# Matmuls that nobody reads, half-wise sums and earlier diagonals in a decoder layer on eight cores

## Chip, cores and metric

The kernel runs on the 8 cores of one Trainium2 chip, which form two dies of four (cores 0 to 3 and 4 to 7). Each core works out 32 of the 256 tokens and reads all weights itself; the cores do not speak to each other. The metric is the device time in microseconds of the slowest core.

## The reference

One layer of a decoder with two attention branches, a product-key mixture of single-neuron experts (PEER) and a gated embedding at the end. Cut to what matters here:

```python
h = layer_norm(alpha * x + mix)                      # mix: both attention branches, gated, times w_out
# PEER: 8 heads, 16 experts each, out of 16384
q = (ht @ w_q).reshape(T, 8, 2, 128)
top_s, top_i = lax.top_k(einsum('thpd,hpnd->thpn', q, sub_keys), 16)
# sums of the two halves' scores, best 16 of 256 pairs: experts, and gates = softmax(best)
a = einsum('td,ted->te', xc, u_tab[experts])
w = gates * gelu(a)
peer = einsum('te,ted->td', w, v_tab[experts])
r = alpha * h + peer
ple = sigmoid(r @ w_ple_gate + b) * (p @ w_ple_proj)
out = layer_norm(r + ple)
```

All is float32.

## The kernel before

**Layout.** A core's 32 tokens are spread over 128 partitions: partition 32 c + t holds quarter c of token t's 1024 columns. A product with a 1024x1024 weight is made by `quartered`: for each of the 8 blocks of 128 input rows, four matmuls with a stationary block of 32 columns write four groups of 32 partitions, 256 columns each. Float32 matmuls show in the trace as two instructions each, so one such step is 8.

**Stages.** Projections, attention, the branches and w_out, the first norm (h), the routing (pwq, sub-keys, top 16), then the gather loop, then the end. SyncE's queue loads the weights in order of use; POOL's queue issues the gathers, and behind them the last five blocks of w_ple_gate and the four of w_ple_proj.

**Gather loop.** 128 partitions times 32 gathers. Gather g brings one expert row per partition, u and v, 2048 floats, into one of 8 slots `uv0` to `uv7` (lines 315 to 345). VectorE makes the dot product of u with h (line 896), ScalarE its gelu (line 679), VectorE a diagonal weight block (`diagonal`, line 888, one of 4 buffers), and TensorE four matmuls that add the weighted v to bank 7 (line 550). Their signal `values_done` frees the slot for gather g + 8. VectorE's order is written out by hand: wait for gather g's landing, dot product of g, then the diagonal of g - 1. The last two gathers (`LATE`) come in halves, u first, so that v of gather 31 lands last; POOL waits for values of gather 23 before it issues that one.

**End.** r = alpha h + bank 7 (line 903), two transposes of r (line 371), 8 steps with w_ple_gate (line 365, in order of landing), ScalarE's sigmoid (line 685) and its table load for the square root (line 686). The four w_ple_proj blocks (line 566) give two halves of 128 columns per group; each half is multiplied by the sigmoid and added to r (lines 912 and 914), which leaves a sum per partition, and ScalarE squares it (line 690). Two matmuls with `avg` add the sums of both halves over the partitions (line 573), two more the squares (line 577). Then come the variance's bias (917, 919), the centred product (922), ScalarE's root (694), its reciprocal (925), the last product (927) and the store.

Of the kernel before, what the change touches and what calls it, by code (L numbers as in the profile page):

```python
# [21 lines left out]
P = 128  # L22
# [6 lines left out]
DQ = D // Q  # L29
# [15 lines left out]
KP = PLE // P  # L45
EXPERTS = NK * NK
GATHERS = PH * TK // Q
SLOTS = 8
LATE = 2
EXPERTS_FROM = (0, TK // 2, TK)  # L50
# [2 lines left out]
HALVES = 2  # L53
# [193 lines left out]
def program(nc, io):  # L247
    m = memory(nc)
    ident = m["consts"][:, C_ID:C_ID + P]
# [9 lines left out]
    sums2, squares2, mean_neg, var_bias = small[:, 74:76], small[:, 76:78], small[:, 78:79], small[:, 79:80]  # L259
# [3 lines left out]
    with ExitStack() as ctx:  # L263
        ps = [ctx.enter_context(nc.psum_tensor(f"bank{b}", [P, 512], F32)) for b in range(8)]
        s = {n: ctx.enter_context(nc.semaphore(n)) for n in SIGNALS}
# [13 lines left out]
        def arrived(eng, name, k=0):  # L279

            steps = m[name].shape[1] // PIECES[name]
            if k % steps == 0:
                eng.wait_ge(loaded[name][k // steps], 16)
# [64 lines left out]
        def _(pe):  # L348
# [7 lines left out]
                                                m[name][:, k, :], start=(k == 0), stop=(k == KD - 1))  # L356
                last.then_inc(full, 1)

            def quartered(bank, at, cols, stationary, name, first=True, begin=0, steps=None):

                steps = m[name].shape[1] if steps is None else steps
                for k in range(steps):
                    arrived(pe, name, begin + k)
                    for c in range(Q):
                        last = nc.tensor.matmul(tile(bank, c, at, at + cols), stationary(k),  # L365
                                                m[name][:, begin + k, c * cols:(c + 1) * cols],
                                                start=(first and k == 0), stop=(k == steps - 1))
                return last

            def turn(bank, at, x, width=P):  # L370
# [3 lines left out]
            of = lambda x: lambda k: cut(m[x][:, k % KQ, :], k // KQ)  # L374


            for k in range(KD):
                arrived(pe, "head", k)
                for n in range(NT):
                    last = nc.tensor.matmul(ps[n][:, 0:CKR], m["xT"][:, k, n * P:(n + 1) * P], m["w_ckv"][:, k, :],  # L380
                                            start=(k == 0), stop=(k == KD - 1))
# [3 lines left out]
            for i in range(ROW_CHUNKS):  # L385
                nc.tensor.matmul(ps[4 + i][:, :], m["rows4"][:, R_SEL:R_SEL + P], m["rows4"][:, i * 512:(i + 1) * 512],  # L386
                                 start=True, stop=True).then_inc(s["rows_full"], 1)
# [5 lines left out]
            for k in range(KD):  # L393
                c, i = divmod(k, KQ)
                last = nc.tensor.matmul(tile(7, c, i * P, (i + 1) * P), own(k), ident, start=True, stop=True)
# [3 lines left out]
            for k in range(KK):  # L399
                for n in range(NT):  # L400
                    last = turn(0, (k * NT + n) * P, m["ckv"][:, n, k * P:(k + 1) * P])
            last.then_inc(s["ckvT_full"], 1)
            for n in range(NT):
                last = turn(1, n * P, m["ckv"][:, n, KVLORA:CKR], ROPE)
# [6 lines left out]
            for n in range(NT):  # L411
                pe.wait_ge(s["k_roped"], n + 1)
                for c in range(KW):
                    last = turn(2 + n, c * P, m["k"][:, n, c * P:(c + 1) * P])
# [16 lines left out]
            for c in range(KW):  # L431
                for k in range(KK):
                    last = nc.tensor.matmul(ps[c // 2][:, c % 2 * T:(c % 2 + 1) * T],  # L433
                                            m["w_kv_up"][:, k, c * P:(c + 1) * P], m["ckvT"][:, k, :],
                                            start=(k == 0), stop=(k == KK - 1))
# [3 lines left out]
            for n in range(NT):  # L439
                for k in range(KK):  # L440
                    last = nc.tensor.matmul(ps[2 + n][:, 0:W], m["ckvT"][:, k, n * P:(n + 1) * P],  # L441
                                            m["w_kv_up"][:, k, W:2 * W], start=(k == 0), stop=(k == KK - 1))
# [6 lines left out]
            for e in range(2):  # L449
                for c in range(Q):  # L450
                    last = nc.tensor.matmul(tile(4, c, e * T, (e + 1) * T), cut(m["qz"][:, e, :], c), m["kT"][:, c, :],
                                            start=True, stop=True)
# [7 lines left out]
            for e in range(2):  # L460
                last = turn(7, (1 + e) * P, m["qm"][:, P + e * ROPE:P + (e + 1) * ROPE], ROPE)
# [3 lines left out]
            for e in range(2):  # L465
                for c in range(Q):
                    nc.tensor.matmul(tile(5, c, e * T, (e + 1) * T), cut(m["qnz"][:, e, :], c), m["knT"][:, c, :],
                                     start=True, stop=False)
# [73 lines left out]
            for c in range(Q):  # L542
                nc.tensor.matmul(tile(4, c, 0, DQ), cut(ident, c), rows[:, R_PLE, :], start=True, stop=False)

            for g in range(GATHERS):
                pe.wait_ge(s["diag_ready"], g + 1)
                if g >= GATHERS - LATE:
                    pe.wait_ge(v_in[g - GATHERS + LATE], 16)
                for c in range(Q):
                    last = nc.tensor.matmul(tile(7, c, 0, DQ), m["w_diag"][:, g % WE, :],  # L550
                                            m[f"uv{g % SLOTS}"][:, D + c * DQ:D + (c + 1) * DQ],
                                            start=(g == 0), stop=(g == GATHERS - 1))
                last.then_inc(s["values_done"], 1)

            pe.wait_ge(s["r_ready"], 1)
            for i in range(KQ):
                turn((1, 5)[i], 0, m["r"][:, i * P:(i + 1) * P]).then_inc(s["rT_full"], 1)
            pe.wait_ge(s["rT_even"], 1)
            pe.wait_ge(s["rT_odd"], 1)
            quartered(4, 0, DQ, of("rT"), "w_ple_gate", first=False).then_inc(s["logits_full"], 1)  # L560

            for i in range(HALVES):
                for k in range(KP):
                    arrived(pe, "w_ple_proj", i * KP + k)
                    for c in range(Q):
                        last = nc.tensor.matmul(tile(PROJ_BANKS[i], c, 0, HC), pT[:, k, :],
                                                m["w_ple_proj"][:, i * KP + k, c * HC:(c + 1) * HC],
                                                start=(k == 0), stop=(k == KP - 1))
                last.then_inc(s["proj_full"], 1)

            for i in range(HALVES):
                pe.wait_ge(s["mean2_part"], i + 1)
                last = nc.tensor.matmul(ps[0][:, 0:1], m["avg"][:], sums2[:, i:i + 1], start=(i == 0), stop=(i == HALVES - 1))
            last.then_inc(s["mean2_full"], 1)
            for i in range(HALVES):
                pe.wait_ge(s["var2_part"], i + 1)
                last = nc.tensor.matmul(ps[3][:, 0:1], m["avg"][:], squares2[:, i:i + 1], start=(i == 0), stop=(i == HALVES - 1))
            last.then_inc(s["var2_full"], 1)

        @block.scalar  # L580
        def _(act):
# [115 lines left out]
        def _(dve):  # L697
# [185 lines left out]
            def diagonal(g):  # L883

                dve.wait_ge(s["gelu_ready"], g + 1)
                if g >= WE:
                    dve.wait_ge(s["values_done"], g - WE + 1)
                nc.vector.tensor_scalar(m["w_diag"][:, g % WE, :], tok, m["act_gelu"][:, g:g + 1], m["gates"][:, g:g + 1],  # L888
                                        ALU.mult, ALU.mult).then_inc(s["diag_ready"], 1)


            dve.wait_ge(s["hrep_ready"], 2)
            for g in range(GATHERS):
                dve.wait_ge(uv_in[g % SLOTS], 16 * (g // SLOTS + 1))
                u = m[f"uv{g % SLOTS}"][:, 0:D]
                nc.vector.scalar_tensor_tensor(out=u, in0=u, scalar=1.0, in1=m["h_rep"][:], op0=ALU.mult, op1=ALU.mult,  # L896
                                               accum_out=m["act"][:, g:g + 1]).then_inc(s["dot_ready"], 1)
                if g:
                    diagonal(g - 1)
            diagonal(GATHERS - 1)  # L900

# [126 lines left out]
```

## Time and profile before

| | us |
|---|---|
| median of 3 runs | 247.31 (247.15 to 247.43) |
| the profiled execution | 246.09 |
| its span, slowest core | 244.2 (the cores: 242.7 to 244.2) |
| PE busy | 146.2 (60%) |
| VectorE busy | 83.5 (34%) |
| ScalarE, POOL busy | 41.3, 41.0 |
| DMA | 78.88 MB, 323 GB/s on average |

The span runs from the first to the last instruction of a core; the device time has some 2 us around it. "Granted clock" is the share of TensorE's full 2.4 GHz that it was given in a stretch: 0.50 is the 1.2 GHz level, 1.00 the 2.4 GHz level. The DMA share is the mean busy share of the core's 16 DMA engines. "Idle before" is the time in which an engine had nothing to do before an instruction, with what ended it.

### The profile page before, as it was taken

Reading aid. Unit: us, or ns where it says so; the run is one execution under the profiler, and the core shown is the slowest. Engines: PE = TensorE matmul, PEld = TensorE weight load, DVE = VectorE, ACT = ScalarE, POOL = GpSimd, SP = SyncE. Lnnn points to the kernel's source line nnn. Section 1 sums busy time; section 2 is a strip of 40 time slices with the busy share of each in tenths; the row PEclk is TensorE's granted clock in tenths of the full one; section 3 lists DMA queues with packets and bytes.
Section 4 is the critical chain, followed back from the end, with each engine's and each line's share of the span. In section 5 each row is a group of like instructions: output and inputs, shape, how many; then the busy total and the mean of one; then the engine's idle time right before and its main releaser. Section 6 shows DMA issues by size and latency. Waiting matters only on the chain.

```text
span 244.2 us, 3041 instructions; the slowest of 8 cores (242.7 to 244.2 us)
## 1 busy us (share of the span) xinstructions
PE 146.2 (60%) x1253; PEld 66.5 (27%) x1253; DVE 83.5 (34%) x257; ACT 41.3 (17%) x111; POOL 41.0 (17%) x47
## 2 busy tenths in 40 slices
PE   0899999999978955765560073333333333325783
PEld 0663448447545521422130010000000000000233
DVE  1003004000311211107709884444444444447103
ACT  2014004103153430120030310000000000001131
POOL 0000000000000000000542044424333434840000
PEclk9997999999999885588555555555555555555575
DMA  7999999999999999999999999999999999999950
GB/s 231 281 330 352 338 348 357 347 338 343 341 326 331 333 352 334 339 346 352 328 347 326 341 329 334 353 331 331 349 334 352 345 342 345 339 315 328 329 180 21
DMA packets 10565, 78.88 MB, mean 323 GB/s; under 512 B 1204, under 2 KB 1332, under 8 KB 3252
## 3 DMA queue, kind: packets, MB, share of 16 engines
q1 hardware_dynamic: 4616, 41.47, 50.0%
q0 software_dynamic: 5936, 37.23, 44.8%
q8 instruction: 10, 0.16, 0.2%
q14 instruction: 3, 0.02, 0.1%
HBM read 78.56 MB, written 0.13 MB: 322 GB/s over the span
## 4 chain that ended last, share of the span: by engine, by line
DMA 47%; PE 35%; DVE 6%; issue 4%; POOL 4%; SPq 2%; ACT 2%; POOLq 0%; DVEq 0%; ACTq 0%
DMA uv<-uv_dram,expert 22%; DMA pwq<-pwq_dram 13%; PE bank L355 12%; DMA w_ple_proj<-w_ple_proj_dram 9%; PE bank L365 8%; PE bank L380 4%; DMA head<-head_dram 3%; POOL uv L320 2%; PE bank L550 2%; PE bank L371 2%; SPq L291 2%; PE bank L386 1%; PE bank L433 1%; PE bank L441 1%; DVE uv L896 1%
## 5 line engine op out<-in xcount | busy, mean ns | idle before, releaser
L550 PE MATMUL bank<-uv,w_diag 128*32 128x256 f32 x256 | 34.6, 634 | 65.1 <-DVE w_diag L888 64.6
L320 POOL DMA_INDIRECT uv<-uv_dram,expert x30 | 31.6, 1054 | 170.8 <-DVE expert L834 117.2
L896 DVE SCALAR_TENSOR_TENSOR uv<-uv,h_rep 128x1024 f32<-128x1024 f32 x32 | 39.2, 1226 | 40.7 <-DMA uv<-uv_dram,expert 40.1
L550 PEld LDWEIGHTS bank<-uv,w_diag 128*32 128x32 f32 x256 | 6.5, 140 | 93.2 <-DVE w_diag L888 91.9
L679 ACT ACTIVATE act_gelu<-act 128x1 f32<-128x1 f32 x32 | 6.5, 203 | 79.4 <-DVE uv L896 79.4
L365 PE MATMUL bank<-pwq,hT 128*32 128x256 f32 x128 | 11.8, 516 | 7.3 <-DMA pwq<-pwq_dram 5.2
L355 PE MATMUL bank<-w_k,head 128*128 128x512 f32 x32 | 15.7, 654 | 0.0
L380 PE MATMUL bank<-head 128*128 128x288 f32 x32 | 9.9, 476 | 7.2 <-DMA head<-head_dram 7.2
L355 PE MATMUL bank<-w_v,head 128*128 128x512 f32 x32 | 13.9, 592 | 0.0
L380 PEld LDWEIGHTS bank<-head 128*128 128x128 f32 x32 | 7.2, 229 | 9.4 <-DMA head<-head_dram 7.2
L888 DVE TENSOR_SCALAR w_diag<-consts,act_gelu,gates 128x32 f32<-128x32 f32 x32 | 9.6, 300 | 0.1
L355 PEld LDWEIGHTS bank<-w_k,head 128*128 128x128 f32 x32 | 6.6, 208 | 9.0 <-issue 9.0
L365 PEld LDWEIGHTS bank<-pwq,hT 128*32 128x32 f32 x128 | 4.3, 137 | 14.5 <-DMA pwq<-pwq_dram 7.5
L355 PEld LDWEIGHTS bank<-w_v,head 128*128 128x128 f32 x32 | 6.0, 190 | 7.2 <-issue 7.2
L365 PE MATMUL bank<-w_out,mergedT 128*32 128x256 f32 x64 | 5.5, 488 | 3.9 <-DMA w_out<-w_out_dram 3.5
L365 PE MATMUL bank<-w_gate,head 128*32 128x256 f32 x128 | 7.3, 380 | 0.0
L803 DVE MAX8 topv<-bank 128x8 f32<-128x128 f32 x4 | 1.0, 290 | 18.4 <-PE bank L535 18.4
L365 PE MATMUL bank<-w_ple_gate,rT 128*32 128x256 f32 x64 | 5.6, 515 | 0.8 <-ACT rT L583 0.4
L749 DVE RECIPROCAL small<-small 128x1 f32<-128x1 f32 x1 | 0.2, 164 | 17.1 <-ACT small L632 17.1
L320 POOL DMA_INDIRECT uv<-uv_dram,half_row x4 | 4.4, 1094 | 4.2 <-PE bank L550 3.7
L239 DVE TENSOR_TENSOR rope_tmp<-k,consts 128x128 f32<-128x128 f32 x2 | 0.6, 293 | 13.2 <-ACT k L583 13.1
L365 PEld LDWEIGHTS bank<-w_gate,head 128*32 128x32 f32 x128 | 4.1, 110 | 2.7 <-issue 0.2
(215 smaller groups left out, 163.0 us busy)
## 6 DMA issues: line engine op xcount, KB each, us to landing
w_gate<-w_gate_dram SPq DMA_DIRECT2D x2, 4096.0 KB, 38.1
pwq<-pwq_dram SPq DMA_DIRECT2D x8, 1024.0 KB, 24.9
w_br<-w_br_dram SPq DMA_DIRECT2D x2, 2048.0 KB, 22.2
w_out<-w_out_dram SPq DMA_DIRECT2D x4, 1024.0 KB, 19.4
w_ple_gate<-w_ple_gate_dram POOLq DMA_DIRECT2D x5, 512.0 KB, 19.9
head<-head_dram SPq DMA_DIRECT2D x2, 1088.0 KB, 8.1
w_k<-w_k_dram SPq DMA_DIRECT2D x2, 1024.0 KB, 13.8
w_q<-w_q_dram SPq DMA_DIRECT2D x1, 2048.0 KB, 20.8
```

Source lines behind the costliest of these rows:

```text
L291: sp.dma_start(m[name][:, k], io[name][:, k]).then_inc(loaded[name][i], 16)
L320: pool.indirect_dma_start(out=dst, out_offset=None, in_=table, in_offset=bass.IndirectOffsetOnAxis(ap=index, axis=0)).then_inc(arrived, 16)
L355: last = nc.tensor.matmul(ps[bank + n][:, 0:cols], m["xT"][:, k, n * P:(n + 1) * P], m[name][:, k, :], start=(k == 0), stop=(k == KD - 1))
L365: last = nc.tensor.matmul(tile(bank, c, at, at + cols), stationary(k), m[name][:, begin + k, c * cols:(c + 1) * cols], start=(first and k ...
L371: return nc.tensor.transpose(ps[bank][0:width, at:at + P], x, ident)
L380: last = nc.tensor.matmul(ps[n][:, 0:CKR], m["xT"][:, k, n * P:(n + 1) * P], m["w_ckv"][:, k, :], start=(k == 0), stop=(k == KD - 1))
L386: nc.tensor.matmul(ps[4 + i][:, :], m["rows4"][:, R_SEL:R_SEL + P], m["rows4"][:, i * 512:(i + 1) * 512], start=True, stop=True).then_inc( ...
L433: last = nc.tensor.matmul(ps[c // 2][:, c % 2 * T:(c % 2 + 1) * T], m["w_kv_up"][:, k, c * P:(c + 1) * P], m["ckvT"][:, k, :], start=(k == ...
L550: last = nc.tensor.matmul(tile(7, c, 0, DQ), m["w_diag"][:, g % WE, :], m[f"uv{g % SLOTS}"][:, D + c * DQ:D + (c + 1) * DQ], start=(g == 0 ...
L679: nc.scalar.activation(m["act_gelu"][:, g:g + 1], m["act"][:, g:g + 1], ACT.Gelu).then_inc(s["gelu_ready"], 1)
L888: nc.vector.tensor_scalar(m["w_diag"][:, g % WE, :], tok, m["act_gelu"][:, g:g + 1], m["gates"][:, g:g + 1], ALU.mult, ALU.mult).then_inc( ...
L896: nc.vector.scalar_tensor_tensor(out=u, in0=u, scalar=1.0, in1=m["h_rep"][:], op0=ALU.mult, op1=ALU.mult, accum_out=m["act"][:, g:g + 1]). ...
```

## The change

Four edits. TensorE gets matmuls whose result nobody reads (`keep_warm`: the identity times columns of `h_rep`, into a free part of bank 3): three of 256 columns after each of gathers 24 to 29, one of 256 columns between every two steps of w_ple_gate, one of 128 columns ahead of each block of w_ple_proj. The sums of the second norm are made half by half: mean and square of the first half, then mean and square of the second. From gather 8 on, VectorE makes the diagonal of g - 1 before it waits for gather g.

```diff
+WARM, WARM_FROM = 3, 24
-            def quartered(bank, at, cols, stationary, name, first=True, begin=0, steps=None):
+            def quartered(bank, at, cols, stationary, name, first=True, begin=0, steps=None, between=None):
...
+                    if between and k < steps - 1:
+                        between(k)
                 return last
...
+            def keep_warm(cols):
+                nc.tensor.matmul(ps[3][:, 256:256 + cols], ident, m["h_rep"][:, 0:cols], start=True, stop=True)
+
             for g in range(GATHERS):
...
                 last.then_inc(s["values_done"], 1)
+                if WARM_FROM <= g < GATHERS - 2:
+                    for _ in range(WARM):
+                        keep_warm(DQ)
...
-            quartered(4, 0, DQ, of("rT"), "w_ple_gate", first=False).then_inc(s["logits_full"], 1)
+            quartered(4, 0, DQ, of("rT"), "w_ple_gate", first=False, between=lambda k: keep_warm(DQ)).then_inc(s["logits_full"], 1)
 
             for i in range(HALVES):
                 for k in range(KP):
+                    keep_warm(P)
                     arrived(pe, "w_ple_proj", i * KP + k)
...
             for i in range(HALVES):
+                first, final = i == 0, i == HALVES - 1
                 pe.wait_ge(s["mean2_part"], i + 1)
-                last = nc.tensor.matmul(ps[0][:, 0:1], m["avg"][:], sums2[:, i:i + 1], start=(i == 0), stop=(i == HALVES - 1))
-            last.then_inc(s["mean2_full"], 1)
-            for i in range(HALVES):
+                mean = nc.tensor.matmul(ps[0][:, 0:1], m["avg"][:], sums2[:, i:i + 1], start=first, stop=final)
+                if final:
+                    mean.then_inc(s["mean2_full"], 1)
                 pe.wait_ge(s["var2_part"], i + 1)
-                last = nc.tensor.matmul(ps[3][:, 0:1], m["avg"][:], squares2[:, i:i + 1], start=(i == 0), stop=(i == HALVES - 1))
-            last.then_inc(s["var2_full"], 1)
+                square = nc.tensor.matmul(ps[3][:, 0:1], m["avg"][:], squares2[:, i:i + 1], start=first, stop=final)
+            square.then_inc(s["var2_full"], 1)
...
             for g in range(GATHERS):
+                if g >= SLOTS:
+                    diagonal(g - 1)
                 dve.wait_ge(uv_in[g % SLOTS], 16 * (g // SLOTS + 1))
...
-                if g:
+                if 0 < g < SLOTS:
                     diagonal(g - 1)
             diagonal(GATHERS - 1)
```

## Rows read from the trace of the kernel before

**Rows 1.** Cores: span and mean granted clock of the two slowest.

```profile
core 0: 244.2 us, clock 0.706
core 1: 244.2 us, clock 0.699
```

**Rows 2.** Stretches, core 1: busy by engine (PE, PEld, DVE, ACT, POOL), granted clock, DMA share, GB/s.

```profile
196.00:200.00 4.00, 1.08 (x8) 0.20 (x8) 2.52 (x4) 0.20 (x1) 1.73 (x2) 0.50 1.00 334
...
236.00:240.00 4.00, 2.75 (x40) 1.42 (x37) 1.17 (x6) 2.67 (x7) 0.00 (x0) 0.78 0.06 23
```

**Rows 3.** Timeline, core 1, one gather: start, duration, engine, line, operation, idle before.

```profile
196.08 1.23 DVE L896 SCALAR_TENSOR_TENSOR uv<-uv,h_rep 128x1024 f32<-128x1024 f32 x1 [1.65 <-DMA uv<-uv_dram,expert]
...
197.23 0.30 DVE L888 TENSOR_SCALAR w_diag<-consts,act_gelu,gates 128x32 f32<-128x32 f32 x1
...
198.93 1.29 DVE L896 SCALAR_TENSOR_TENSOR uv<-uv,h_rep 128x1024 f32<-128x1024 f32 x1 [1.41 <-DMA uv<-uv_dram,expert]
```

**Rows 4.** View of the tile uv, core 1: time from issue to landing.

```profile
DMA to landing us min/median/max: 15.8/18.5/24.3
```

**Rows 5.** Timeline, core 0, from the last gather's matmuls to the last operation.

```profile
227.95 1.08 PE L550 MATMUL bank<-uv,w_diag 128*32 128x256 f32 x8 [0.17 <-DMA uv<-uv_dram,half_row]
229.09 0.42 DVE L903 SCALAR_TENSOR_TENSOR r<-h,bank 128x256 f32<-128x256 f32 x1 [2.40 <-PE bank L550]
...
230.68 6.49 PE L365 MATMUL bank<-w_ple_gate,rT 128*32 128x256 f32 x64 [0.43 <-ACT rT L583]
...
238.94 0.47 PE L566 MATMUL bank<-w_ple_proj,consts 128*32 128x128 f32 x8 [0.17 <-DMA w_ple_proj<-w_ple_proj_dram]
...
240.40 0.58 PE L577 MATMUL bank<-small,avg 128*128 128x1 f32 x4
...
240.77 0.22 DVE L919 SCALAR_TENSOR_TENSOR small<-bank,small 128x1 f32<-128x1 f32 x1
240.91 0.48 DVE L922 SCALAR_TENSOR_TENSOR y_out<-z,bank,rows 128x256 f32<-128x256 f32 x1
241.09 0.26 ACT L694 ACTIVATE small<-bank,small 128x1 f32<-128x1 f32 x1 [0.55 <-PE bank L577]
...
241.58 0.48 DVE L927 SCALAR_TENSOR_TENSOR y_out<-y_out,small,rows 128x256 f32<-128x256 f32 x1
```

**Rows 6.** Timeline, core 1, the same end.

```profile
230.08 4.91 PE L365 MATMUL bank<-w_ple_gate,rT 128*32 128x256 f32 x56 [0.43 <-ACT rT L583]
...
238.36 0.47 PE L566 MATMUL bank<-w_ple_proj,consts 128*32 128x128 f32 x8 [0.16 <-DMA w_ple_proj<-w_ple_proj_dram]
...
240.02 0.99 PE L577 MATMUL bank<-small,avg 128*128 128x1 f32 x4
...
241.60 0.48 DVE L927 SCALAR_TENSOR_TENSOR y_out<-y_out,small,rows 128x256 f32<-128x256 f32 x1
```

**Rows 7.** Timeline, core 5, whose granted clock was 1.00 from 228 us on.

```profile
228.44 0.42 DVE L903 SCALAR_TENSOR_TENSOR r<-h,bank 128x256 f32<-128x256 f32 x1 [1.97 <-PE bank L550]
...
229.78 2.83 PE L365 MATMUL bank<-w_ple_gate,rT 128*32 128x256 f32 x48 [0.43 <-ACT rT L583]
...
235.05 0.64 PE L365 MATMUL bank<-w_ple_gate,rT 128*32 128x256 f32 x8 [1.21 <-DMA w_ple_gate<-w_ple_gate_dram]
```

**Rows 8.** Stretches, core 0, columns as in rows 2.

```profile
84.00:87.00 3.00, 1.93 (x26) 1.04 (x18) 0.85 (x2) 0.00 (x0) 0.00 (x0) 0.81 0.96 336
...
236.00:236.50 0.50, 0.50 (x15) 0.09 (x9) 0.00 (x0) 0.00 (x0) 0.00 (x0) 0.73 0.26 107
238.50:239.00 0.50, 0.33 (x12) 0.06 (x8) 0.38 (x3) 0.49 (x2) 0.00 (x0) 0.81 0.14 33
```

**Rows 9.** Stretches, core 2, columns as in rows 2.

```profile
84.00:87.00 3.00, 1.61 (x26) 0.72 (x17) 0.85 (x2) 0.28 (x1) 0.00 (x0) 1.00 1.03 352
237.00:240.00 3.00, 2.15 (x32) 1.33 (x24) 1.44 (x8) 2.27 (x7) 0.00 (x0) 1.00 0.06 22
```

**Rows 10.** Stretch within the w_k stage, core 1: full 128x128 weights, 512 columns.

```profile
25.00:30.00 5.00, 5.00 (x13) 2.25 (x12) 0.00 (x0) 0.00 (x0) 0.00 (x0) 1.00 0.96 333
```

## Prediction, made before the changed kernel was run

> **What bounds the kernel now.** I read the spans of the cores first [rows 1]: cores 0 and 1 end together at 244.2 us, the slowest of the eight, so an edit counts only as far as it moves these two. The profiled execution took 246.09 us, so 1.9 us lie outside the span. Sums are made against it and carried as a difference to 247.31 us, the median of the runs, which is 1.22 us higher.
>
> Then the stretches of the gather loop [rows 2]: the DMA engines are busy all the time at 334 GB/s, while PE works 1.08 us of every 4 at a granted clock of 0.50, the 1.2 GHz level. One step of the loop [rows 3] shows how it is paced: dot products 2.85 us apart, each started by a landing (128 x 2048 floats at 334 GB/s are 3.1 us). A gather needs 18.5 us to land [rows 4], so about six are on their way at any time, and the DMA queue never runs empty. Only bytes matter here.
>
> Last I read the end, on core 0 [rows 5] and core 1 [rows 6]. The DMA share falls to 0.06 [rows 2], about one engine in sixteen, which still brings the last w_ple_proj blocks. The last block starts its matmuls at 238.94 on core 0 and 238.36 on core 1; from there to the start of the last VectorE operation it is 2.64 us on core 0 and 3.24 on core 1. So the end is the last block's landing plus a chain of small operations. PE only has to be through with w_ple_gate by then: on core 0 it is at 230.68 + 6.49 = 237.17, 1.77 us ahead of that block.
>
> **The gather diagonals.** Before, the diagonal of gather g-1 stands behind the dot product of g, so behind g's landing: the one at 197.23 belongs to the gather before the dot at 196.08 [rows 3]. Now it follows its own dot after a wait for ScalarE's gelu. The matmuls and the slot's next gather move up by some 2.5 us. On VectorE the next dot waits about 0.35 us (gelu) and 0.3 us (the diagonal) longer; the idle time of 1.41 and 1.65 us ahead of each dot [rows 3] hides that. If landings bunch it could cost up to 0.65 us on the last dot, but the last values wait for their own transfer (PE idle until half_row landed, [rows 5]). On the other side, seven gathers on their way instead of six could raise the rate only if the queue had gaps. Ends: 0, and from 334 GB/s to no more than the 352 that core 2 drew at 84 us [rows 9]: some 5% of the 62 us in which gathers are reissued, 3.2 us. I take 0: the share is 1.00 [rows 2]; rival 3 takes half of the upper end.
>
> **Three unread matmuls after gathers 24 to 29.** Price of one: float32, 128x128 stationary, 256 columns. In the w_k stage 13 instructions of 512 columns fill 5 us at clock 1.00 [rows 10]; with two instructions a matmul that is some 0.4 us for 256 columns. Core 5 ran its w_ple_gate steps (four column groups side by side, 256 columns) at clock 1.00: 48 instructions, six steps, in 2.83 us; less the 0.64 us which one step takes alone, 0.44 us a step [rows 7]. I take 0.44 for either, so 0.54 at 0.81 and 0.88 at 0.50. Cold, a gather costs PE 1.08 + 2.6 = 3.7 us, longer than the 3.1 us step: PE is then busy without a break and lags by some 0.6 us per gather, until its clock rises. Nothing queued behind it needs those values soon: the last gather, v of 31, waits for values of gather 23, which come before the first unread matmul. Cost 0.
>
> What it buys: PE enters the end at a higher clock. The last gather's matmuls take 0.64 instead of 1.08 us, and from r to the first w_ple_gate matmul it takes 1.34 us on core 5 [rows 7] against 1.59 on core 0 [rows 5]. Together 0.69 us at 1.00; at 0.81 I take 0.5.
>
> **Unread matmuls within w_ple_gate and w_ple_proj.** This is the term that decides. Seven of 256 columns now stand between the eight steps and four of 128 columns ahead of the w_ple_proj blocks, all in PE's order and so ahead of the real ones. The stretch is 15 units of 256 columns and 8 of 128. Which clock? Core 0 rose at about 236.2 and was at 0.81 at 238.5, and it had 0.81 at 84 us too, while core 2 had 1.00 in both stretches [rows 8, 9]. So I price both.
> - At 1.00, core 0: start 230.68 - 0.69 = 229.99; 15 x 0.44 gives 236.6; 8 x 0.22 gives 238.4, ahead of the last block at 238.94. Cost 0.
> - At 0.81, core 0: start 230.18; 15 x 0.53 gives 238.1; 8 x 0.265 gives 240.25; with 0.2 us to drain, 240.45 against 238.94 + 0.47 = 239.41. Cost 1.0 us. Core 1 gives the same from 230.08 before (its first w_ple_gate matmul, [rows 6]): 229.58 + 7.95 + 2.12 + 0.2 = 239.85 against 238.83, again 1.0.
>
> (0.53 is between 0.427/0.81, 1024 cycles of 2.4 GHz, and 0.54.) Behind this waits ScalarE, whose sigmoid and table load follow the logits, and then the sums.
>
> The Trainium skill (TensorE: Matmul & The Clock Gate, Part 1, "Seeing it yourself") speaks against the change: a peak-current limit takes a whole die to 13/16 of the clock once three of its cores run dense matmuls. The level agrees (0.81), the whole die does not: core 2 kept 1.00 beside core 0. By that rule all eight cores would pay the 1.0 us, not two; the forecast's time would stand and its chance would rise.
>
> **Half-wise sums.** The second half now has one square sum left behind its mean instead of two, and mean 2 stands behind the wait for the first half's squares. On core 0, warm, this saves nothing: ScalarE's root (241.09) waits for the last sum (240.98) and equally for VectorE's 219 ns operation at 240.77 (240.99), and VectorE itself is busy to 241.39 [rows 5]. On core 1, at 0.50, the sums end at 240.02 + 0.99 = 241.01 and hold the root up; saving half is worth some 0.4 us. A warm clock alone gives core 1 0.60 us (3.24 - 2.64), and the two overlap: 0.6 in all. The new wait costs nothing unless logits come late, as in the 0.81 case, where it is within the 1.0.
>
> **Sum.** With cores 0 and 1 at 0.81: core 0 +1.0, core 1 +1.0 - 0.6 = +0.4; the slowest core goes from 244.2 to 245.2. Where core 0 is not also the one whose stream ends last, less: I take +0.8, so 248.1 us.
>
> **Rivals.**
> 1. All cores at 1.00 in the end (core 5 was, from 228 us on). Core 0 gains 0, so 0 to -0.1, or +0.3 where a switch between full and column-wise weights costs PE something that no row shows: 247.4 us. For it: core 2 shows 1.00 late. Against: core 0, one of the slowest two, does not.
> 2. The finale decides: in the timed runs the slowest core is one that has gone cold, as core 1 had, and it now keeps 1.00: -0.6, so 246.7 us. It needs rival 1 as well.
> 3. The queue had gaps and a deeper one fills them: -1.6, 245.7 us. Against it stands the DMA share.
> 4. The unread matmuls do not hold the clock, and w_ple_gate starts at 0.50. Core 0 worked from 230.68 to 236.2 at 0.50 before it rose. That is 6.4 of the 15 units; the other 8.6 at 0.44 to 0.53 and the rest give 241.9 to 243.1: +2.5 to +3.7, about 250.4 us. The change then fails to do what it says. Against it: cores held 0.81 and 1.00 while PE was busy 54 to 64% [rows 8, 9], and the loop would be at 1.9 of 3.1 us.
>
> The point from which the sign turns: 18.5 units (15, and the 8 halves less the last block's own) have to fit between the start at about 230.1 and the last block at 238.94 on core 0: 8.84 us, 0.48 us a unit.
>
> **How the numbers follow.** Forecast (0.81 on the slowest cores) 0.47, rival 1 0.22, rival 2 0.16, rival 3 0.07, rival 4 0.08. A measurement can tell about 0.2%, 0.5 us, from no change. The forecast's own range is 247.5 to 248.9, from +0.2 to +1.6 (0.1 us lost per switch); a sliver, 0.03, is within 0.2%. Slower 0.44 + 0.08 = 0.52; same 0.22 + 0.03 = 0.25; faster 0.23. Leaving out rivals 3 and 4 the range is 246.6 to 249.0.
>
> **What would show it.** Right: granted clock over 0.5 on every core from about 215 us on; core 0 or 1 at 0.81; the last w_ple_gate matmul later than 237.2 on the spans' clock; the last w_ple_proj matmuls no longer waiting for their transfer but back to back behind unread ones; same last landing. The step before each gather's diagonal no longer ends with a landing, and gathers take about 21 us to land. Wrong: clock 1.00 on core 0, last blocks still waiting for DMA, or a last landing earlier by over 0.5 us.

## The result, and the profile after

The changed kernel takes 252.97 us, the median of 6 runs (252.03 to 254.42); the kernel before took 247.10 us on the same chip (6 runs, 246.47 to 247.43). The ratio is 1.025 (1.022 to 1.028). It is slower, as forecast, but by 5.9 us, not by 0.8: the time lies 4.0 us above the top of the range.

The profiled execution is the slowest of the six, 254.42 us. Its page, sections 1 and 5, answers to the table of the kernel before:

```profile
span 252.6 us, 3157 instructions; the slowest of 8 cores (246.3 to 252.6 us)
PE 157.4 (62%) x1311; PEld 74.3 (29%) x1311; DVE 89.1 (35%) x257; ACT 41.3 (16%) x111; POOL 49.7 (20%) x47
L321 POOL DMA_INDIRECT uv<-uv_dram,expert x30 | 39.2, 1305 | 161.5 <-DVE expert L845 117.9
...
L549 PE MATMUL bank<-h_rep,consts 128*128 128x256 f32 (+1 forms) x58 | 18.3, 436 | 0.0
```

L549 is the unread matmul: 58 instructions, 18.3 us of PE. The spans answer to [rows 1]; the slowest and the fastest core:

```profile
core 5: 252.6 us, clock 0.768
core 6: 246.3 us, clock 0.773
```

Core 5, now the slowest, has a higher mean clock than any core before, and core 6, whose mean is about the same, is 6.3 us faster. A mean over the kernel does not tell what the end does.

Where the time went is visible in the chain of waits of core 5, here in order of time (start, duration, what it is):

```profile
208.88 21.97 DMA uv<-uv_dram,half_row
230.99 1.12 PE bank L556 x8
...
233.72 1.08 PE bank L366 x8
234.81 1.15 PE bank L549 x2
235.96 1.01 PE bank L366 x8
236.97 1.15 PE bank L549 x2
238.12 0.57 PE bank L366 x8
238.69 0.63 PE bank L549 x2
```

After the last landing no transfer stands in the chain. From 233.72 up to the w_ple_proj blocks it is PE alone, a step of w_ple_gate (L366) and an unread matmul (L549) in turn. A pair takes 1.01 + 1.15 = 2.16 us at first and 0.57 + 0.63 = 1.20 us from 238.12 on. The stretches of the same core, columns as in rows 2, show why it changes there:

```profile
222.00:226.00 4.00, 2.50 (x16) 1.21 (x14) 2.53 (x6) 0.41 (x2) 0.00 (x0) 1.00 0.98 330
226.00:230.00 4.00, 1.08 (x8) 0.23 (x8) 1.54 (x3) 1.69 (x3) 0.00 (x0) 0.72 1.01 328
230.00:234.00 4.00, 2.04 (x14) 0.75 (x18) 0.71 (x2) 0.28 (x1) 0.00 (x0) 0.50 1.01 324
234.00:238.00 4.00, 4.00 (x20) 1.21 (x12) 0.00 (x0) 0.00 (x0) 0.00 (x0) 0.50 0.65 250
238.00:242.00 4.00, 4.00 (x39) 1.52 (x38) 0.00 (x0) 0.00 (x0) 0.00 (x0) 1.00 0.06 20
```

While the unread matmuls run between gathers the clock is 1.00. They stop at gather 29; in the next 4 us PE works 1.08, and the clock falls to 0.50 and stays there until w_ple_gate has run for some 4 us. So on this core the unread matmuls held the clock up to gather 29, and not where it was wanted.

That is not the whole loss. Core 6 kept 1.00 through the end (timeline: start, duration, engine, line, operation, idle before):

```profile
229.37 0.64 PE L366 MATMUL bank<-w_ple_gate,rT 128*32 128x256 f32 x8 [0.43 <-ACT rT L594]
...
233.53 0.30 PEld L549 LDWEIGHTS bank<-h_rep,consts 128*128 128x128 f32 x2 [0.41 <-issue]
233.53 0.70 PE L549 MATMUL bank<-h_rep,consts 128*128 128x256 f32 x2
234.16 0.16 PEld L366 LDWEIGHTS bank<-w_ple_gate,rT 128*32 128x32 f32 x8 [0.33 <-issue]
234.16 0.64 PE L366 MATMUL bank<-w_ple_gate,rT 128*32 128x256 f32 x8
...
237.76 0.64 PE L366 MATMUL bank<-w_ple_gate,rT 128*32 128x256 f32 x8
...
241.07 0.43 PE L576 MATMUL bank<-w_ple_proj,consts 128*32 128x128 f32 x8
```

With no cold stretch at all, w_ple_gate takes 237.76 + 0.64 - 229.37 = 9.03 us. Before, this core's last block began at 238.47, when its transfer had landed:

```profile
238.47 0.42 PE L566 MATMUL bank<-w_ple_proj,consts 128*32 128x128 f32 x8 [0.22 <-DMA w_ple_proj<-w_ple_proj_dram]
```

Now it begins at 241.07, 2.6 us later, though r was earlier (the last gather's matmuls began at 227.33 instead of 227.87).

Two terms then. The means over the eight cores, read from the cores' timelines of each profiled execution (S is the start of the first w_ple_gate matmul; the last column is from the last block's start to the last VectorE operation's):

| kernel | S | w_ple_gate | its end to the last block | last block to last operation |
|---|---|---|---|---|
| before | 230.2 | 6.08 | 1.93 | 2.68 |
| after | 231.1 | 10.75 | 2.67 | 2.58 |

w_ple_gate is 4.67 us longer and the blocks 0.74; the finale is 0.1 shorter. S is 0.9 us later, most of all on core 5, whose last landing was late (its last gather's matmuls began at 230.99, before at 227.34); the same kernel profiled on another chip (below) does not repeat it.

### The profile page after: what moved, and what is told of

It is laid out like the page before. It is cut to its first block, busy times and chain, and to the rows that moved or that the text cites. A ratio compares the mean times of both kernels' runs of the same rounds, so it can differ in the third digit from the quotient of the medians.

```text
span 252.6 us, 3157 instructions; the slowest of 8 cores (246.3 to 252.6 us)
## 1 busy us (share of the span) xinstructions
PE 157.4 (62%) x1311; PEld 74.3 (29%) x1311; DVE 89.1 (35%) x257; ACT 41.3 (16%) x111; POOL 49.7 (20%) x47
## 4 chain that ended last, share of the span: by engine, by line
DMA 50%; PE 38%; issue 3%; POOL 3%; DVE 2%; SPq 2%; ACT 1%; POOLq 0%; DVEq 0%
DMA uv<-uv_dram,expert 26%; DMA pwq<-pwq_dram 13%; PE bank L356 12%; PE bank L366 9%; DMA uv<-uv_dram,half_row 9%; PE bank L383 4%; DMA head<-head_dram 3%; PE bank L549 3%; POOL uv L321 3%; SPq L292 2%; PE bank L556 2%; PE bank L374 2%; PE bank L389 1%; PE bank L436 1%; PE bank L444 1%
## 5 line engine op out<-in xcount | busy, mean ns | idle before, releaser
L321 POOL DMA_INDIRECT uv<-uv_dram,expert x30 | 39.2, 1305 | 161.5 <-DVE expert L845 117.9
L556 PE MATMUL bank<-uv,w_diag 128*32 128x256 f32 x256 | 32.2, 596 | 61.4 <-DVE w_diag L899 56.9
L549 PE MATMUL bank<-h_rep,consts 128*128 128x256 f32 (+1 forms) x58 | 18.3, 436 | 0.0
L366 PE MATMUL bank<-pwq,hT 128*32 128x256 f32 x128 | 10.8, 481 | 8.0 <-DMA pwq<-pwq_dram 8.0
L899 DVE TENSOR_SCALAR w_diag<-consts,act_gelu,gates 128x32 f32<-128x32 f32 x32 | 13.4, 418 | 6.6 <-ACT act_gelu L690 6.5
L549 PEld LDWEIGHTS bank<-h_rep,consts 128*128 128x128 f32 x58 | 10.8, 212 | 8.4 <-issue 7.6
L366 PEld LDWEIGHTS bank<-pwq,hT 128*32 128x32 f32 x128 | 4.2, 132 | 14.4 <-DMA pwq<-pwq_dram 10.8
L366 PE MATMUL bank<-w_out,mergedT 128*32 128x256 f32 x64 | 5.1, 447 | 5.0 <-DMA w_out<-w_out_dram 4.5
L366 PE MATMUL bank<-w_gate,head 128*32 128x256 f32 x128 | 7.3, 380 | 0.0
L321 POOL DMA_INDIRECT uv<-uv_dram,half_row x4 | 5.5, 1380 | 3.9 <-PE bank L556 3.7
L366 PE MATMUL bank<-w_ple_gate,rT 128*32 128x256 f32 x64 | 6.0, 452 | 0.4 <-ACT rT L594 0.4
```

The source lines that it names most:

```text
L321: pool.indirect_dma_start(out=dst, out_offset=None, in_=table, in_offset=bass.IndirectOffsetOnAxis(ap=index, axis=0)).then_inc(arrived, 16)
L549: nc.tensor.matmul(ps[3][:, 256:256 + cols], ident, m["h_rep"][:, 0:cols], start=True, stop=True)
```

## Experiments

Two theories stood at the start. A: PE's own order in the end is the loss, by the price of the pair and the clock. B: the diagonals' new order delays the last landing. The ratios (95% interval) are to the kernel before on the same chip; on these chips it takes 250.0 to 250.8 us.

**The end's unread matmuls alone taken out.**

```diff
-            quartered(4, 0, DQ, of("rT"), "w_ple_gate", first=False, between=lambda k: keep_warm(DQ))...
+            quartered(4, 0, DQ, of("rT"), "w_ple_gate", first=False)...
...
-                    keep_warm(P)
```

> The changed kernel without its unread matmuls between the w_ple_gate steps and ahead of the w_ple_proj blocks; those after gathers 24 to 29, the half-wise sums and the diagonals' new order stay. Theory A (the loss is PE's own stretch from r to the last block, where a step with its unread matmul takes 1.20 us at clock 1.00 and 2.17 at 0.50): the last block's matmuls wait for its transfer again, time back to 247.1 us or up to 0.6 below, ratio 0.997 to 1.001. Theory B (the diagonals' new order lets the gathers land later; r came 1.2 us later on average over the cores in the changed kernel's trace): 1 to 2 us stay, 248.1 to 249, ratio 1.004 to 1.008.

Measured 1.0029 (1.0003 to 1.0055): the loss goes with them, all but 0.3%. The number lies between the two forecasts, and the interval reaches into both. (The 1.2 us by which r came later is 1.05 by the timelines.) The blocks wait for their transfers again, and on three cores the clock is at 0.50 in the finale, on a fourth in a part of it. Core 3's timeline:

```profile
243.49 1.29 PE L575 MATMUL bank<-w_ple_proj,consts 128*32 128x128 f32 x16 [1.58 <-DMA w_ple_proj<-w_ple_proj_dram]
...
247.16 0.49 DVE L939 SCALAR_TENSOR_TENSOR y_out<-y_out,small,rows 128x256 f32<-128x256 f32 x1
```

**The loop's unread matmuls alone taken out.**

```diff
-                if WARM_FROM <= g < GATHERS - 2:
-                    for _ in range(WARM):
-                        keep_warm(DQ)
```

> The changed kernel without the three unread matmuls after each of gathers 24 to 29; those in the end stay. If the pairs of the end are the loss and the clock only scales them (theory A): every core starts w_ple_gate at 0.50, two to three pairs of 2.17 us before the clock rises, the other five at 1.2 to 1.5: the last w_ple_gate step ends 11 to 12.5 us after it starts, time 252.5 to 254.5 us, equal to the changed kernel or up to 1.5 us above. If the unread matmuls of the loop are themselves the loss: back to about 248 us.

1.0215 (1.0193 to 1.0237), at the lower edge of theory A's forecast (252.5 over 247.1 is 1.022); w_ple_gate takes 11.2 us in the mean. Those of the loop neither cause the loss nor prevent it.

**The diagonals' order alone, on the kernel before.**

```diff
+                if g >= SLOTS:
+                    diagonal(g - 1)
                 dve.wait_ge(uv_in[g % SLOTS], 16 * (g // SLOTS + 1))
...
-                if g:
+                if 0 < g < SLOTS:
                     diagonal(g - 1)
```

> The kernel before with only the diagonals' new order from gather 8 on. Theory A: no change, 246.6 to 247.6 us, since the DMA queue is never empty; gathers take about 21 us to land instead of 18.5. Theory B: 1 to 2 us slower, ratio 1.004 to 1.008, with r later by as much. If the queue had gaps: faster by up to 1.6 us.

0.9996 (0.9981 to 1.0012). B falls. The gathers do take longer to land (core 1, answering to [rows 4]), since they are issued earlier into a queue that was never empty:

```profile
DMA to landing us min/median/max: 10.8/20.7/23.9
```

**The half-wise sums alone, on the kernel before.** The diff's last TensorE part and nothing else.

> The kernel before with only the half-wise sums. On a core at clock 1.00 in the finale nothing, on one that has gone to 0.50 some 0.4 us: 246.8 to 247.2 us, ratio 0.998 to 1.001.

0.9991 (0.9976 to 1.0007): no difference.

**The changed kernel again**, on another chip, on which the column-wise form, the filled hole and the kernel with only the finale kept warm (all below) ran as well. The other four below ran on yet another.

> The changed kernel unaltered, as the measure for the runs beside it: 1.022 to 1.028 of the kernel before. The r to first-step times and the clock of each core differ from run to run; a w_ple_gate step with its unread matmul takes 1.20 us on a core at 1.00 and 2.17 at 0.50 in any of them.

1.0239 (1.0214 to 1.0265). S is 233.9 in the mean, against 234.2 and 234.4 in the two kernels above that have no unread matmul (on their chip, where the kernel before takes 250.8 us, here 250.5), and w_ple_gate takes 10.91 us. The later S of the first profile does not come back, so it is not part of the cause.

**Unread matmuls in the shape of the real ones**: four with 32 weight columns each, in place of one with 128. The columns that stream through, 256 per step, are the same.

```diff
-                nc.tensor.matmul(ps[3][:, 256:256 + cols], ident, m["h_rep"][:, 0:cols], ...)
+                for c in range(Q):
+                    nc.tensor.matmul(tile(3, c, 256, 256 + cols), cut(ident, c), m["h_rep"][:, 0:cols], ...)
```

> The changed kernel with the unread matmuls made column-wise like the real ones: four with 32 columns of weights side by side instead of one with 128, same number of streamed columns and so the same PE time by the prediction's unit. Theory A1 (a step with its unread matmul costs 1.20 us instead of twice 0.44 because the shape of the weights alternates and the pipe drains at each turn): 0.9 us a pair at 1.00, 1.75 at 0.50; w_ple_gate ends 2 to 3 us sooner after its start and the w_ple_proj blocks wait for their transfer on the warm cores; ratio 1.003 to 1.010. Theory A2 (an unread matmul costs what it costs, whatever its shape): 1.20 and 2.17 a pair, ratio as the changed kernel's, 1.022 to 1.028.

1.0106 (1.0078 to 1.0133), just above the expected 1.010, with the interval reaching into it: 256.38 - 253.09 = 3.3 of the repeat's 5.9 us are gone, by the shape alone: the clock was no better, since all eight cores went through the first steps at 0.50. Core 2, timeline:

```profile
235.62 1.08 PE L366 MATMUL bank<-w_ple_gate,rT 128*32 128x256 f32 x8 [0.43 <-ACT rT L595]
...
236.44 1.11 PE L550 MATMUL bank<-h_rep,consts 128*32 128x256 f32 x8
...
237.30 1.11 PE L366 MATMUL bank<-w_ple_gate,rT 128*32 128x256 f32 x8
...
240.08 0.62 PE L550 MATMUL bank<-h_rep,consts 128*32 128x256 f32 x8
240.30 0.35 PEld L366 LDWEIGHTS bank<-w_ple_gate,rT 128*32 128x32 f32 x8
240.51 0.62 PE L366 MATMUL bank<-w_ple_gate,rT 128*32 128x256 f32 x8
```

A pair from 235.62 to 237.30 is 1.7 us at clock 0.50, its second half from 236.44 on 0.86, and half a pair from 240.08 to 240.51 is 0.43 us at 1.00. The weight load at 240.30 starts 0.21 us ahead of its matmuls, beside the group that runs. In core 6's timeline of the changed kernel the load at 234.16 starts together with its matmuls, and so does the one at 233.53. So a pair of two shapes costs 1.20 - 2 x 0.43 = 0.34 us more at 1.00, and 2.16 - 2 x 0.86 = 0.44 at 0.50. It is the change that costs, not the 128 columns: five unread matmuls of 128 columns in a row (the first row of the next experiment) take 2.43 us, so 0.43 us each after the first one's 0.70. The starts of the loads suggest that at a change of shape a load is no longer hidden behind the matmuls before it; that this is the whole of the 0.34 us, no run shows.

**The hole before the end filled**: unread matmuls after gathers 29, 30 and 31 too (5, 4 and 2).

```diff
-                if WARM_FROM <= g < GATHERS - 2:
-                    for _ in range(WARM):
+                if g >= WARM_FROM:
+                    for _ in range({GATHERS - 3: 5, GATHERS - 2: 4, GATHERS - 1: 2}.get(g, WARM)):
```

> The changed kernel with more unread matmuls where PE stood idle between the loop and w_ple_gate: five after gather 29, four after 30, two after 31. It splits the loss. If the clock fell because PE stood idle there, and the cold pairs are some 3 of the 6 us: every core enters w_ple_gate at 1.00 or 0.81, all pairs take 1.20 to 1.40, ratio 1.008 to 1.015 (cores 6 and 7 of the changed kernel, which stayed at 1.00, ended 2.6 us and 4.6 us later than before). If the clock falls anyway, or the cold pairs are not what makes the rest: 1.020 to 1.028.

1.0214 (1.0186 to 1.0243): a miss of the first range. The number lies in the second, but the clock did not fall. It was at 1.00 on all cores, and w_ple_gate takes 9.03 us in the mean, 1.9 less than in the repeat. But S moved from 233.9 to 235.3. Core 4, timeline:

```profile
228.85 2.43 PE L549 MATMUL bank<-h_rep,consts 128*128 128x256 f32 x10
...
233.89 0.64 PE L556 MATMUL bank<-uv,w_diag 128*32 128x256 f32 x8
234.46 1.13 PE L549 MATMUL bank<-h_rep,consts 128*128 128x256 f32 x4
...
236.23 0.64 PE L366 MATMUL bank<-w_ple_gate,rT 128*32 128x256 f32 x8 [0.43 <-ACT rT L594]
```

The last gather's matmuls (233.89) no longer wait for a landing but for the unread ones ahead of them, and the transposes of r stand behind two more. What the clock gave, the filling took.

**Both: column-wise, and the hole filled more thinly** (5, 3 and 1).

```diff
+                for c in range(Q):
+                    nc.tensor.matmul(tile(3, c, 256, 256 + cols), cut(ident, c), ...)
...
+                    for _ in range({GATHERS - 3: 5, GATHERS - 2: 3, GATHERS - 1: 1}.get(g, WARM)):
```

> The column-wise form of the unread matmuls together with a filled gap (five after gather 29, three after 30, one after 31, all column-wise). If the loss is the turns between the shapes plus the fallen clock and nothing else, both are gone: w_ple_gate takes some 6.5 us from its first step to its last on a core at 1.00, the blocks wait for their transfer again, and what stays is that the fill stands before w_ple_gate: 0.5 to 1 us, ratio 1.001 to 1.006. If a part of the loss is elsewhere (landings, the loop): above 1.008.

1.0045 (1.0023 to 1.0066), as expected. w_ple_gate takes 7.25 us in the mean. Core 2 began it at 0.81 (the last steps are at 1.00) and was at it from 234.84 to 241.75 + 0.64 = 242.39:

```profile
234.84 0.74 PE L366 MATMUL bank<-w_ple_gate,rT 128*32 128x256 f32 x8 [0.43 <-ACT rT L595]
...
235.88 0.75 PE L366 MATMUL bank<-w_ple_gate,rT 128*32 128x256 f32 x8
...
241.75 0.64 PE L366 MATMUL bank<-w_ple_gate,rT 128*32 128x256 f32 x8
```

A unit is 0.52 us here (half of 235.88 - 234.84), the prediction's 0.53: its price was that of one shape throughout. It is over the 0.48 us from which the prediction let the sign turn. From S to the last block it is 9.0 to 9.4 us on the four cores that began at 0.81 and 8.0 to 9.0 on the four at 1.00, against 8.0 in the mean before.

**Half the columns between the steps**: 128 instead of 256, in the changed kernel. A price per turn would leave its 0.34; a price per column would halve all.

```diff
-            ..., between=lambda k: keep_warm(DQ))...
+            ..., between=lambda k: keep_warm(P))...
```

> The changed kernel with 128 instead of 256 columns in each unread matmul between the w_ple_gate steps. It parts what is streamed from what a turn costs. By the turn's fixed price of 0.34 us at 1.00: a pair takes 0.99 instead of 1.20 us, seven save 1.5 us at 1.00 and 3 at 0.50: ratio 1.013 to 1.019. If the price went with the columns: 0.82 a pair, 2.7 us or more saved, ratio below 1.013.

The pair fits: on core 6 it is 0.99 us at 1.00 (240.30 to 241.29) and 1.73 at 0.50 (233.83 to 235.56). Less 0.43 + 0.22 at 1.00 and 0.86 + 0.43 at 0.50 for what streams, that is 0.34 and 0.44 again: the change of shape has a price of its own, the same for half the columns.

```profile
233.83 1.08 PE L366 MATMUL bank<-w_ple_gate,rT 128*32 128x256 f32 x8 [0.43 <-ACT rT L594]
...
235.56 1.08 PE L366 MATMUL bank<-w_ple_gate,rT 128*32 128x256 f32 x8
...
240.30 0.64 PE L366 MATMUL bank<-w_ple_gate,rT 128*32 128x256 f32 x8
...
241.29 0.64 PE L366 MATMUL bank<-w_ple_gate,rT 128*32 128x256 f32 x8
```

The time does not fit as well: 1.0213 (1.0177 to 1.025), above the expected 1.013 to 1.019, with the lower end of the interval inside it. In the profiled execution, the fastest of the four (253.62 us, the median is 255.16), w_ple_gate is 1.65 us shorter than in the repeat; the medians, 0.26% apart, give some 0.65. S and the landings differ between executions by more than that.

**Without the unread matmuls ahead of the blocks.**

```diff
-                    keep_warm(P)
```

> The changed kernel without the unread matmuls ahead of the w_ple_proj blocks; those between the w_ple_gate steps stay. The blocks have landed by the time PE comes to them, so each saves the turn and the unread columns: 0.775 to 0.22 or 0.25 us a block at 1.00, 2.0 to 2.2 us for four: ratio 1.014 to 1.018. If those matmuls hid behind landings, as the prediction had it at 1.00: as the changed kernel, 1.022 to 1.026.

1.0195 (1.0158 to 1.0233): less was saved than expected. The blocks do take 2.2 us less than in the repeat (0.47 us from the end of w_ple_gate to the last one, in place of 2.67), but from there to the last operation it is now 3.42 us in place of 2.59. With w_ple_gate late and the blocks in one go, ScalarE's chain behind the logits decides, on core 2:

```profile
245.64 1.06 PE L575 MATMUL bank<-w_ple_proj,consts 128*32 128x128 f32 x32
...
246.29 1.28 ACT L696 ACT_TABLE_LOAD   x1
...
247.70 0.29 ACT L700 ACTIVATE squared<-z 128x128 f32<-128x128 f32 x1
...
248.13 0.38 PE L587 MATMUL bank<-small,avg 128*128 128x1 f32 x2 [0.65 <-ACT squared L700]
...
248.38 0.36 PE L583 MATMUL bank<-small,avg 128*128 128x1 f32 x2
248.60 0.36 PE L587 MATMUL bank<-small,avg 128*128 128x1 f32 x2
```

The table load ends at 247.57, only then come the squares; and by the half-wise order the second mean (248.38), whose input VectorE had written by 247.58, stands behind the first half's squares. This is the wait that the prediction priced at nothing "unless logits come late". It is not what decides: the second half's squares, which the variance needs, end their sum still later (248.60 + 0.36).

**Only the finale kept warm**: kernel before, half-wise sums, and a column-wise unread matmul of 128 columns ahead of each block.

```diff
             for i in range(HALVES):
                 for k in range(KP):
+                    for c in range(Q):
+                        nc.tensor.matmul(tile(3, c, 256, 256 + P), cut(ident, c), m["h_rep"][:, 0:P], ...)
                     arrived(pe, "w_ple_proj", i * KP + k)
```

> The kernel before with the half-wise sums and one column-wise unread matmul of 128 columns ahead of each w_ple_proj block, nothing else. By theory A1 such a pair takes 0.44 us at 1.00, less than the 0.63 us between two blocks' landings, so it costs nothing and keeps the finale at its higher clock: ratio 0.996 to 1.000. By theory A2 the pair takes 0.77 us and the last block is up to 0.5 us late: 1.000 to 1.003.

**The same finale, with the loop's unread matmuls and the diagonals of the change**, none in w_ple_gate.

```diff
-            quartered(..., "w_ple_gate", first=False, between=lambda k: keep_warm(DQ))...
+            quartered(..., "w_ple_gate", first=False)...
...
-                    keep_warm(P)
+                    keep_columns(P)
```

> The changed kernel without unread matmuls in w_ple_gate and with column-wise ones of 128 columns ahead of the w_ple_proj blocks; loop, sums and diagonals as changed. A test of why the kernel without any in the end (1.0029) was not faster: if it was the finale going to 0.50 on some cores (3.7 us from the last blocks to the end on its slowest core, against 2.6), it is held at its higher clock here: ratio 0.997 to 1.001. If the loop's unread matmuls cost by themselves: 1.002 to 1.005 again.

1.0023 (1.0003 to 1.0044) and 1.0028 (1.0009 to 1.0047). Both miss the first range and lie in the second. For the finale alone the second range's reason does not hold: on core 6 a column-wise unread matmul and the block behind it start 0.22 us apart, and the last three blocks wait for their transfers. The finale is as it was meant to be, 2.55 to 2.58 us on every core in place of 2.68 in the mean before, and w_ple_gate takes 5.90 and 6.26 us. Yet the kernels are 0.2 to 0.3% slower, as was the first experiment, whose finale had gone cold. A cold finale doesn't explain it, since these two have none.

The recorded spans of the cores part the three. With only the finale kept warm the mean over the eight cores is that of the kernel before (247.58 against 247.68 us); only the slowest core is later (249.25 against 248.77). In the two kernels that have the loop's unread matmuls the mean itself is later: 247.60 against 247.10 here, 248.10 against 247.63 in the first experiment. The diagonals alone and the sums alone leave it where it was (247.66 and 247.60 against 247.63). So half a microsecond may well be the price of the loop's unread matmuls, but no run has them alone, and it stays open. No version was clearly faster than the kernel before.

## Why the prediction was wrong, and where it was right

**The step that failed** is "I take 0.44 for either" in the term that decides. 0.44 us is the price of a step of 256 columns behind a step of its own shape ([rows 7], again 0.43 in the column-wise kernel, and 0.43 for unread ones in a row). An unread matmul with 128 weight columns between two steps costs 0.77: the pair is 1.20 us, not 0.88. The stretch from S to the end of the blocks, priced at 15 x 0.44 + 8 x 0.22 = 8.4 us at 1.00, took 241.07 + 0.43 - 229.37 = 12.1 on core 6: eleven pairs at 0.34 us make 3.7. Put into the prediction's own sum, 229.99 + 12.1 = 242.1 against 239.41 is +2.7 us at full clock; core 6's last block came 2.6 us later. The break-even of 0.48 us a unit was worked out and stands: a pair of 1.20 is 0.60 a unit, too much at any clock, while the column-wise 0.43 at 1.00 fits.

Rival 1 had named the mechanism, "+0.3 where a switch between full and column-wise weights costs PE something that no row shows". Its size was for the whole stretch, and the upper end of the range held 0.1 us per switch, 0.8 us above the forecast. No row showed the price, but it could have been bounded per pair and multiplied by eleven: 0.3 us a pair, 3.3 us in all, would have put the upper bound near the result.

The Trainium skill (TensorE: Matmul & The Clock Gate, Part 3, "What overlaps and what doesn't") has a rule that bears on it: weight loads overlap matmuls in flight only where their row groups differ. At the change of shape the trace agrees: the loads at 233.53 and 234.16 start only with their own matmuls. Between column-wise groups it does not: all rows are in use in both, and the load runs 0.21 us ahead.

**The clock** was the second miss. Core 3 ran its steps at 0.81, the forecast's case, and even there a pair takes 1.41 us (231.01 to 232.42), not 1.06:

```profile
231.01 0.73 PE L366 MATMUL bank<-w_ple_gate,rT 128*32 128x256 f32 x8 [0.43 <-ACT rT L594]
...
232.42 0.74 PE L366 MATMUL bank<-w_ple_gate,rT 128*32 128x256 f32 x8
```

But cores 0, 1, 2, 4 and 5 began w_ple_gate at 0.50: rival 4, held at 0.08. In the loop up to gather 29 the clock stayed up on seven cores, as the prediction had argued from its rows (core 3 fell to 0.50 for some 3 us at 223, having worked 0.69 of the 2 us before 222); but it did not ask what PE does between the last unread matmul of the loop and S, where nothing was added. The trace before shows such a stretch: 1.08 us of work in 4, at 0.50 [rows 2]. Two cold pairs on core 5 cost 2 x 0.96 = 1.9 us over core 6's 9.03, which makes its 10.96; on the five cores it is 1.7 (core 4) to 3.1 us (cores 1 and 2, three cold pairs and then 0.81). Rival 4's price, +2.5 to +3.7, had the same unit in it and was too small for that reason; the two terms together, 2.7 and 1.7 to 3.1, are 4.4 to 5.8, beside the 5.9 us measured. Nor did core 5 get the 0.69 us that the prediction booked ahead of S: from its last gather's matmuls to S it is 233.72 - 230.99 = 2.73 us, as on core 0 before (230.68 - 227.95, [rows 5]).

**Right**, each shown by a run: the direction; the diagonals alone cost nothing; the sums alone cost nothing; the loss is PE's order within w_ple_gate and ahead of the blocks; and the last blocks stand behind unread matmuls instead of behind their transfers, as here on core 5:

```profile
244.61 0.49 PE L549 MATMUL bank<-h_rep,consts 128*128 128x128 f32 x2
...
245.81 0.43 PE L576 MATMUL bank<-w_ple_proj,consts 128*32 128x128 f32 x8
...
247.35 0.43 PE L576 MATMUL bank<-w_ple_proj,consts 128*32 128x128 f32 x8
```

The direction came out in part by luck: the forecast's +0.8 us stood on the 0.81 clock alone, and at 1.00 the prediction had a cost of 0, yet core 6, at 1.00, was 2.6 us late too. The loop's unread matmuls, also priced at 0, were not run alone.

**The account** of the 2.4%, by kernels: the change of shape takes 1.0239 down to 1.0106; filling the hole as well, to 1.0045 (filling it without the change of shape only to 1.0214); no unread matmul in the end at all, to 1.0029. That remainder is the part left open.

## What to carry to other kernels

Price an inserted operation by a row in which it alternates with the same neighbours, and where there is none, bound the price per insertion and multiply it by their number. An unread matmul on an in-order engine costs like a real one as soon as the stretch is no longer covered by a landing; compare the padded stretch, at each clock level, with the cover. Here the feeding that was to keep the clock up stopped two gathers before the end of the loop, and five of eight cores came to w_ple_gate at 0.50; the feeding that closed the hole held 1.00 on all eight, but stood ahead of the work that sets the start.

## What the runs showed of the hardware

- Alternating 128 weight columns with groups of 32 costs 0.34 us a pair at 1.00, 0.37 at 0.81 (1.41 - 1.04) and 0.44 at 0.50. It changes far less than the clock, and it is the same for 128 columns streamed as for 256.
- The 0.81 level came to a whole die in the changed kernel, where before only cores 0 and 1 had shown it at 84 us. The windows of core 0 and of core 4, one of each die:

```profile
222.00:226.00 4.00, 3.31 (x21) 1.73 (x23) 3.25 (x8) 0.58 (x3) 0.00 (x0) 0.81 1.02 354
```

```profile
222.00:226.00 4.00, 2.15 (x15) 1.21 (x14) 3.23 (x8) 0.46 (x3) 0.00 (x0) 1.00 1.01 338
```

  From 214 to 222 us cores 0, 1 and 3 show 0.81 as well, core 2 from 216 on, and all four of the other die 1.00. That would agree with the whole-die limit of the Trainium skill (TensorE: Matmul & The Clock Gate, Part 1, "Seeing it yourself"), which the prediction weighed. Other runs do not: with the same work on all eight cores, 0.81 came to cores 4 and 5 alone (without the unread matmuls ahead of the blocks), to 6 and 7 alone (half the columns), and to 2, 3, 6 and 7 (column-wise, hole filled), the rest of the die at 1.00. In these runs it goes by pairs of cores. In the changed kernel it adds to the price on that die, 1.41 for 1.20 a pair, but the slowest core of this execution is on the other.
- Earlier diagonals often put a small VectorE operation beside POOL's issue of a gather, and in the mean both get longer: the issue from 1066 to 1305 ns and the diagonal from 299 to 418 ns (core 5, groups of one line; 1266 and 410 with the diagonals' order alone). With that order alone 146 of the 272 issues on the eight cores overlap a diagonal, before 66. One that does takes 1527 ns in the mean, one that does not 952 (before 1508 and 946). A diagonal that overlaps an issue takes 485 ns, one that does not 304; before, it was 297 and 299, so what lengthens the diagonal is not shown. The kernel's time is the same (0.9996).
